# Weight slots loaded and split in halves, from the output projection on, in a two-layer trunk on eight cores

## Chip, cores and metric

The kernel runs on the 8 cores of one Trainium2 chip, all with the same program. The metric is device time of the slowest core, in microseconds. The profile is of one execution, and times within it count from its start.

## What is computed

A decoder trunk of two layers on 512 tokens of width 2048, all in float32. Cut to what matters (cos, sin: rotary tables):

```python
h = x
for i in range(2):
    u = rmsnorm(h, norm_g[i])
    if i == 0:
        y = mla_mixer(u, a_w_in, ..., a_w_out, cos, sin)   # (silu(gate) * attention) @ a_w_out
    else:
        b_gate, c_gate, hid, gate = split(u @ b_w_in, 4)   # b_w_in: 2048 x 8192
        t = causal_conv3(c_gate * hid)
        y = (silu(gate) * b_gate * t) @ b_w_out            # 2048 x 2048
    h = h + y
    e = rmsnorm(p[i] @ ple_w_proj[i], ple_norm_g[i])       # 256 x 2048
    h = h + sigmoid(h @ ple_w_gate[i] + ple_b_gate[i]) * e # 2048 x 2048
```

The attention is latent attention with 16 heads: x is projected to two latents of 512, from which queries, keys and values are made.

## The kernel before

**Tokens and precision.** Each core works on 64 tokens of its own and 2 before them (for the convolution), 66 in all, with latents and keys for all 512. Every core reads all weights. Each float32 operand is split into two fp32r parts, hi (rounded by a copy on ScalarE) and lo (the rest, by a subtract on the vector engine), and a product is three matmuls, hi*hi, hi*lo and lo*hi (`three`, line 601). Where only the 64 own tokens are wanted, hi and lo of the activations lie side by side, and two matmuls do (lines 668 and 669).

**Slots.** The weights come in 176 slots, numbered in the order of their use (`STAGES`, line 76): ckv 8, cq 4, gate 16, q 8, kv 7, e0 2, kv_last 1, then aout (output projection) 16 from slot 46, ple0 (gate of the embedding) 16, conv (input projection of layer two) 64, e1 2, bout 16, ple1 16. A slot is 128 partitions x 2048 columns of float32, 1 MiB (ckv 1152 columns, q 1536). A dense product of 512 output columns takes four slots, each of four pieces of 512 columns (`dense_slot`, line 651).

**The way of a slot.** SyncE loads it into a raw buffer (loop at line 512, usual load at line 549). ScalarE rounds it from there into `w_hi` (`prefetch`, line 1029; whole slots at line 1049, pieces at line 1044, the last slot's quarters at line 1039). The vector engine writes raw minus hi into `w_lo` (`prefetch`, line 1393; whole slots at line 1407, pieces at line 1399) and adds one to `weights_split` for each piece. TensorE waits for `weights_split` and multiplies. `w_hi` and `w_lo` are rings of 3 slots: ScalarE rounds slot s when TensorE has used slot s - 3 (`weights_used`, line 1034).

**Raw buffers.** Five buffers of `w_raw` are always there. Others lie over tensors that are dead by then (`EARLY`, line 89): latent_raw (2) and key_raw (2) from slots 51 to 54 on, and own_raw, query_raw and root_raw until slot 70 (`LENT_UNTIL`). So up to 12 buffers are in turn in the output projection, and 9 later. A slot takes the buffer whose last slot is oldest; `RAW_BEFORE[s]` is that slot, and SyncE requests s when `RAW_BEFORE[s]` is split in whole (line 522). SyncE's order is the order of the slots, so each wait also holds back all later loads. Slots 49, 51 to 54 and 56 wait for steps of the attention besides (lines 529 to 541).

**Pieces.** `PIECES` (line 202) says into how many pieces a slot is rounded and split: two for slot 36 (first of kv), 173 and 174, four for slot 175, one for the others. Slot 175 is also loaded in four quarters, each with a semaphore; all others (but ckv slot 0) are one DMA each. `SPLIT_COUNT` and `piece_count` turn pieces into counts of `weights_split`. TensorE's `dense_slot` waits piece by piece wherever a slot has several.

**Order of the work.** `UNITS` (line 181) lists the products of one slot each from aout on. ScalarE and the vector engine go through the same list with a lag of 2 units: first the tail of an earlier item (sigmoid, bank copies, residual, norms, the convolution), then `prefetch` up to two slots ahead (lines 1386 and 1852). SyncE's stores of the output stand behind all loads (line 550).

Of the kernel before, what the change touches and what calls it, by code (L numbers as in the profile page):

```python
# [56 lines left out]
KPS = SLOT // CHUNK  # L57
# [22 lines left out]
FIRST, WIDTH, STAGE_OF = {}, [], []  # L80
# [4 lines left out]
SLOTS = len(WIDTH)  # L85
# [7 lines left out]
TILE_RAW, TILES_LENT_UNTIL = ROOT_RAW + 1, FIRST["kv"]  # L93
EARLY.update({FIRST["cq"] + 1: TILE_RAW, FIRST["cq"] + 2: TILE_RAW + 1})
FRONT_RAW, FRONTS = TILE_RAW + 2, 4
RAW_BUFFER, RAW_LOADS, RAW_BEFORE, _last = [], [], [], {}
# [102 lines left out]
TAIL_LAG = 2  # L199


PIECES = {FIRST["kv"]: 2, SLOTS - 3: 2, SLOTS - 2: 2, SLOTS - 1: KPS}
LAST_ITEM, HALVES = ("ple1", CHUNKS - 1), 2
SPLIT_COUNT, _n = [], 0
for _s in range(SLOTS):
# [4 lines left out]
def piece_count(s, piece):  # L210

    return SPLIT_COUNT[s] - PIECES.get(s, 1) + piece + 1

# [44 lines left out]
def build(nc, A, out):  # L258
    ctx = ExitStack()
    with ctx:  # L260
# [3 lines left out]
        def sem(name):  # L264
            return ctx.enter_context(nc.semaphore(name))
# [115 lines left out]
        def sems(*names):  # L381
            return [sem(n) for n in names]
# [2 lines left out]
        raw_loaded = [sem(f"raw_loaded{i}") for i in range(FRONT_RAW + FRONTS)]  # L385
        half_loaded, half_hi, half_split, own_loaded = sems("half_loaded", "half_rounded", "half_split", "own_loaded")
        last_loaded = [sem(f"last_loaded{i}") for i in range(KPS)]
        weights_hi, weights_split, weights_used = sems("weights_hi", "weights_split", "weights_used")
        cols_loaded, pos_loaded, mask_loaded, p_loaded = sems("cols_loaded", "pos_loaded", "mask_loaded", "p_loaded")
        x_loaded = [sem(f"x_loaded{i}") for i in range(len(X_CHUNKS))]  # L390
# [99 lines left out]
        def pieces_of(s):  # L490
            width = SLOT // PIECES[s]
            return [slice(b * width, (b + 1) * width) for b in range(PIECES[s])]

# [6 lines left out]
        @block.sync  # L500
        def _(sp):
            def load_x(c):

                a, b = X_CHUNKS[c]
                to = N["x_head"] if b <= X_HEAD else B["x_rest"]
                sp.dma_start(to[:, a:b, :], A["x"][a:b].rearrange("k p n -> p k n")).then_inc(x_loaded[c], 16)

            load_x(0)
            sp.dma_start(raw_slot(0)[:, 0:CKV], A["w_ckv"][0][:, 0:CKV]).then_inc(half_loaded, 16)
            load_x(1)  # L510
            sp.dma_start(raw_slot(0)[:, CKV:], A["w_ckv"][0][:, CKV:]).then_inc(raw_loaded[RAW_BUFFER[0]], 16)
            for s in range(1, SLOTS):
                for c in X_BEFORE_SLOT.get(s, ()):
                    load_x(c)
                if s == 4:
                    sp.dma_start(p_raw[:], A["p"]).then_inc(p_loaded, 16)
                    sp.dma_start(mask[ROPE:], A["mask"]).then_inc(mask_loaded, 16)
                    sp.dma_start(edge[:], A["edge"]).then_inc(mask_loaded, 16)
                if s == OWN_COLUMNS_BEFORE:
                    sp.dma_start(x_own[:], A["x_own"]).then_inc(own_loaded, 16)  # L520
                if RAW_BEFORE[s] is not None:
                    sp.wait_ge(weights_split, SPLIT_COUNT[RAW_BEFORE[s]])
                first = EARLY.get(s)
                if first in (TILE_RAW, TILE_RAW + 1):

                    tiles = (first - TILE_RAW + 1) * X_HEAD
                    sp.wait_ge(weights_used, tiles // 2)
                    sp.wait_ge(own_copied, tiles // X_HEAD)
                if first == OWN_RAW:
                    sp.wait_ge(weights_used, slot_of("gate", CHUNKS - 1, SPC - 1) + 1)  # L530
                if first == QUERY_RAW:
                    sp.wait_ge(scores_done, LATE_Q_HEADS)
                if first in (LATENT, LATENT + 1):
                    sp.wait_ge(weights_used, KV_SLOT["k", GROUPS - 1] + 1)
                if first in (KEYS, KEYS + 1):

                    sp.wait_ge(scores_done, HEADS - 2 + 2 * (first - KEYS))
                if first == ROOT_RAW:

                    sp.wait_ge(r_spread, HEADS)  # L540
                    sp.wait_ge(scaled, HEADS)
                if s == SLOTS - 1:

                    for b in range(KPS):
                        w = slice(b * CHUNK, (b + 1) * CHUNK)
                        sp.dma_start(raw_slot(s)[:, w], A["w_" + STAGE_OF[s]][SOURCE[s]][:, w]).then_inc(last_loaded[b], 16)
                    continue
                src = A["w_" + STAGE_OF[s]][SOURCE.get(s, s - FIRST[STAGE_OF[s]])]
                sp.dma_start(raw_slot(s), src).then_inc(raw_loaded[RAW_BUFFER[s]], 16)
            for j in range(CHUNKS - 1):  # L550
                sp.wait_ge(out_ready, j + 1)
                sp.dma_start(out[j], out_sb[:, j % 2].rearrange("p k n -> p (k n)")).then_inc(stored[j % 2], 16)
            for half in range(HALVES):
                of = half_tiles(half)
                sp.wait_ge(out_ready, CHUNKS + half)
                sp.dma_start(out[CHUNKS - 1][:, of.start * OWN:of.stop * OWN],
                             out_sb[:, (CHUNKS - 1) % 2, of].rearrange("p k n -> p (k n)")).then_inc(stored[(CHUNKS - 1) % 2], 16)
            sp.wait_ge(stored[0], 16 * 2)
            sp.wait_ge(stored[1], 16 * (1 + HALVES))
# [466 lines left out]
        def _(act):  # L1026
            hi_next = [0]

            def prefetch(upto):

                for s in range(hi_next[0], min(upto + 1, SLOTS)):
                    if s >= RING:

                        act.wait_ge(weights_used, s - RING + 1)
                    if s == SLOTS - 1:
                        for b in range(KPS):
                            w = slice(b * CHUNK, (b + 1) * CHUNK)
                            act.wait_ge(last_loaded[b], 16)
                            act.activation(w_hi[:, s % RING, w], raw_slot(s)[:, w], ACT.Copy).then_inc(weights_hi, 1)
                        continue  # L1040
                    act.wait_ge(raw_loaded[RAW_BUFFER[s]], 16 * RAW_LOADS[s])
                    if s in PIECES:
                        for w in pieces_of(s):
                            act.activation(w_hi[:, s % RING, w], raw_slot(s)[:, w], ACT.Copy).then_inc(weights_hi, 1)
                        continue
                    if s == 0:
                        act.activation(w_hi[:, 0, CKV:2 * CKV], raw_slot(0)[:, CKV:], ACT.Copy).then_inc(weights_hi, 1)
                        continue
                    act.activation(w_hi[:, s % RING, 0:WIDTH[s]], raw_slot(s), ACT.Copy).then_inc(  # L1049
                        weights_hi, 1)  # L1050
                hi_next[0] = max(hi_next[0], min(upto + 1, SLOTS))
# [893 lines left out]
```

## Time and profile before

| what | us |
|---|---|
| median of 3 runs | 672.05 |
| their lowest and highest | 669.68, 687.36 |
| the profiled execution's own time | 668.39 |
| its span, slowest core (0) | 666.6 |
| spans of the 8 cores | 662.3 to 666.6 |

| engine | busy us | share |
|---|---|---|
| TensorE, matmuls | 608.3 | 91% |
| TensorE, weight loads | 446.5 | 67% |
| vector engine (DVE) | 528.2 | 79% |
| ScalarE (ACT) | 476.2 | 71% |
| GpSimd (POOL) | 48.3 | 7% |
| DMA queue of SyncE, share of 16 engines | 184.40 MB | 84.8% |

The span runs from the first to the last instruction on the slowest core; the execution's own time holds 1.8 us more. Matmuls overlap in the pipeline and their ends are modelled, so TensorE's share is no measure of how near it is to its peak. The shares are means over stages with different limits. A load's "us to landing" counts from its issue, the time behind other loads in the queue included. In rows of the trace L is a line of the kernel, SPq is SyncE's queue, and mean or median times of one instruction are in ns.

### The profile page before, as it was taken

The numbers are of one execution on the slowest core, as the hardware profiler recorded it, in microseconds if no ns is written. First come the engines' busy times: TensorE is split into PE (matmuls) and PEld (weight loads), VectorE is DVE, ScalarE is ACT, GpSimd is POOL, SyncE is SP. The second block draws the span as 40 slices with busy tenths as digits, with TensorE's granted clock in tenths as the row PEclk, the third lists the DMA queues.
The fourth block names the chain that finished last, engine by engine and source line by source line (L and its number), as shares of the span: only waits on it lengthen the run. The fifth ranks groups of instructions, "written<-read, shape, count | busy, mean of one in ns | idle before, by whom it ended". The sixth has DMA issues, their size and how long they took to land.

```text
span 666.6 us, 8532 instructions; the slowest of 8 cores (662.3 to 666.6 us)
## 1 busy us (share of the span) xinstructions
PE 608.3 (91%) x3308; PEld 446.5 (67%) x3308; DVE 528.2 (79%) x578; ACT 476.2 (71%) x531; POOL 48.3 (7%) x41
## 2 busy tenths in 40 slices
PE   8999999989999999999998978998989977877776
PEld 8998565777888887666665546666656555655555
DVE  4977989896555456789989989898898786888876
ACT  6875888876655557877688767777676668776585
POOL 0001100012112110100006500000000000000000
PEclk9999999999999999999999998998999989999998
DMA  8997999993111468799999999999999999999991
GB/s 243 312 328 268 270 331 314 303 310 131 64 64 65 128 190 263 219 308 337 301 315 323 323 329 319 331 343 343 337 339 332 336 342 337 336 340 339 338 313 44
DMA packets 29654, 185.09 MB, mean 278 GB/s; under 512 B 3312, under 2 KB 4336, under 8 KB 9264
## 3 DMA queue, kind: packets, MB, share of 16 engines
q1 hardware_dynamic: 29328, 184.40, 84.8%
q8 instruction: 26, 0.43, 0.3%
q10 hardware_dynamic: 288, 0.16, 0.1%
q14 instruction: 12, 0.10, 0.1%
HBM read 184.03 MB, written 0.52 MB: 277 GB/s over the span
## 4 chain that ended last, share of the span: by engine, by line
PE 51%; DVE 18%; DMA 18%; ACT 8%; issue 3%; POOL 0%; SPq 0%; ACTq 0%; DVEq 0%
PE banks L605 14%; PE banks L607 14%; PE banks L606 14%; DVE w_lo L1407 12%; DMA w_raw<-in_w_ple 7%; ACT w_hi L1049 5%; DMA w_raw<-in_w_e 4%; DMA w_raw<-in_w_bout 3%; DMA w_raw<-in_w_conv 3%; PE banks L827 2%; PE banks L668 2%; PE banks L669 2%; PE banks L792 1%; DMA ckv_raw<-in_w_ckv 1%; PE banks L970 1%
## 5 line engine op out<-in xcount | busy, mean ns | idle before, releaser
L1407 DVE TENSOR_TENSOR w_lo<-w_raw,w_hi 128x2048 fp32r<-128x2048 f32 (+2 forms) x100 | 220.7, 2219 | 48.3 <-ACT w_hi L1049 47.9
L1049 ACT ACTIVATE w_hi<-w_raw 128x2048 fp32r<-128x2048 f32 (+2 forms) x100 | 185.2, 1857 | 58.7 <-PE banks L607 28.7
L668 PE MATMUL banks<-w_hi,u_both 128*128 128x512 f32 x192 | 82.3, 429 | 29.2 <-DVE w_lo L1407 28.3
L669 PE MATMUL banks<-w_lo,u_both 128*128 128x512 f32 x192 | 79.1, 412 | 0.0
L1407 DVE TENSOR_TENSOR w_lo<-latent_raw,w_hi 128x2048 fp32r<-128x2048 f32 x27 | 61.7, 2290 | 11.0 <-ACT w_hi L1049 10.8
L668 PEld LDWEIGHTS banks<-w_hi,u_both 128*128 128x128 f32 x192 | 37.9, 197 | 47.7 <-DVE w_lo L1407 24.4
L1407 DVE TENSOR_TENSOR w_lo<-key_raw,w_hi 128x2048 fp32r<-128x2048 f32 x26 | 59.2, 2289 | 5.6 <-ACT w_hi L1049 5.4
L1049 ACT ACTIVATE w_hi<-latent_raw 128x2048 fp32r<-128x2048 f32 x27 | 51.7, 1914 | 16.7 <-PE banks L669 7.9
L1049 ACT ACTIVATE w_hi<-key_raw 128x2048 fp32r<-128x2048 f32 x26 | 49.7, 1916 | 19.2 <-PE banks L607 6.5
L605 PE MATMUL banks<-w_hi,u_hi 128*66 128x512 f32 x128 | 50.6, 395 | 2.4 <-DVE w_lo L1407 2.4
L607 PE MATMUL banks<-w_hi,u_lo 128*66 128x512 f32 x128 | 50.3, 393 | 0.0
L606 PE MATMUL banks<-w_lo,u_hi 128*66 128x512 f32 x128 | 50.2, 392 | 0.0
L669 PEld LDWEIGHTS banks<-w_lo,u_both 128*128 128x128 f32 x192 | 38.2, 199 | 7.3
L605 PE MATMUL banks<-w_hi,x_hi 128*128 128x288 f32 x128 | 38.0, 297 | 0.4 <-DVE w_lo L1474 0.4
L668 PE MATMUL banks<-w_hi,yc_both 128*128 128x512 f32 x64 | 27.5, 429 | 11.3 <-DVE w_lo L1407 8.1
L606 PE MATMUL banks<-w_lo,x_hi 128*128 128x288 f32 x128 | 37.8, 295 | 0.0
L607 PE MATMUL banks<-w_hi,x_lo 128*128 128x288 f32 x128 | 37.6, 294 | 0.0
L605 PE MATMUL banks<-w_hi,xo_hi 128*66 128x512 f32 x80 | 31.9, 399 | 0.9 <-DVE w_lo L1407 0.9
L607 PE MATMUL banks<-w_hi,xo_lo 128*66 128x512 f32 x80 | 31.5, 394 | 0.0
L606 PE MATMUL banks<-w_lo,xo_hi 128*66 128x512 f32 x80 | 31.4, 392 | 0.0
L605 PEld LDWEIGHTS banks<-w_hi,u_hi 128*66 128x66 f32 x128 | 17.5, 136 | 15.6 <-DVE w_lo L1407 2.5
L605 PE MATMUL banks<-w_hi,h_hi 128*66 128x512 f32 x64 | 25.3, 395 | 1.7 <-DVE w_lo L1407 1.7
(306 smaller groups left out, 1368.4 us busy)
## 6 DMA issues: line engine op xcount, KB each, us to landing
w_raw<-in_w_conv SPq DMA_DIRECT2D x36, 1024.0 KB, 12.8
w_raw<-in_w_ple SPq DMA_DIRECT2D x15, 1024.0 KB, 23.5
latent_raw<-in_w_conv SPq DMA_DIRECT2D x14, 1024.0 KB, 12.7
key_raw<-in_w_conv SPq DMA_DIRECT2D x14, 1024.0 KB, 13.8
w_raw<-in_w_gate SPq DMA_DIRECT2D x12, 1024.0 KB, 9.7
latent_raw<-in_w_ple SPq DMA_DIRECT2D x8, 1024.0 KB, 17.1
w_raw<-in_w_bout SPq DMA_DIRECT2D x8, 1024.0 KB, 24.4
w_raw<-in_w_aout SPq DMA_DIRECT2D x7, 1024.0 KB, 5.4
```

The lines of the kernel that those rows point to most:

```text
L605: pe.matmul(dst, sh, mh, start=start, stop=False)
L606: pe.matmul(dst, sh, ml, start=False, stop=False)
L607: return pe.matmul(dst, sl, mh, start=False, stop=stop)
L668: pe.matmul(dst, still[0][:, k, :], mh, start=k == 0, stop=False)
L669: mm = pe.matmul(dst, still[0][:, k, :], ml, start=False, stop=k == KT - 1)
L792: mm = pe.matmul(banks[:, SUMS_BANK, m:m + 1], squares[:, i, t * P:(t + 1) * P], ones[:, 0:1], start=True, stop=True)
L827: mm = pe.matmul(dst[:, 0:moving.shape[-1]], still, moving, start=m == 0, stop=m == len(products) - 1)
L970: mm = pe.matmul(banks[:, turn_bank(n), i * OWN:(i + 1) * OWN], src[:, i * P:(i + 1) * P], fold[:], start=True, stop=True)
L1049: act.activation(w_hi[:, s % RING, 0:WIDTH[s]], raw_slot(s), ACT.Copy).then_inc(weights_hi, 1)
L1407: dve.tensor_tensor(w_lo[:, s % RING, 0:WIDTH[s]], raw_slot(s), f32(w_hi[:, s % RING, 0:WIDTH[s]]), ALU.subtract).then_inc(weights_split, 1)
```

## The change

Slots 46 to 174 (`IN_HALVES`) are loaded as two DMAs of 1024 columns each, and all of them are rounded and split in two pieces. SyncE requests the first half when the first piece of the slot that had the buffer before is split, and the second half when the whole of it is. The first half counts on the buffer's `raw_loaded`, the second on a new semaphore `rest_loaded` of that buffer, and ScalarE waits for it ahead of the second piece. If the slot before isn't one of the halved ones, both requests wait for the whole of it. The early buffers' waits for the attention stay ahead of the first half. TensorE and the vector engine need no edit: they wait by `PIECES`.

```diff
-PIECES = {FIRST["kv"]: 2, SLOTS - 3: 2, SLOTS - 2: 2, SLOTS - 1: KPS}
+PIECES = {s: 2 for s in range(FIRST["aout"], SLOTS - 1)}
+PIECES.update({FIRST["kv"]: 2, SLOTS - 3: 2, SLOTS - 2: 2, SLOTS - 1: KPS})
+IN_HALVES = range(FIRST["aout"], SLOTS - 1)
+HALF_LOADS = [sum(RAW_BUFFER[r] == RAW_BUFFER[s] for r in IN_HALVES if r <= s) for s in range(SLOTS)]
...
+        rest_loaded = [sem(f"rest_loaded{i}") for i in range(TILE_RAW)]
...
-                if RAW_BEFORE[s] is not None:
-                    sp.wait_ge(weights_split, SPLIT_COUNT[RAW_BEFORE[s]])
+                before = RAW_BEFORE[s]
+                if before is not None:
+                    sp.wait_ge(weights_split, piece_count(before, 0) if s in IN_HALVES else SPLIT_COUNT[before])
...
+                if s in IN_HALVES:
+                    first_half, rest = pieces_of(s)
+                    sp.dma_start(raw_slot(s)[:, first_half], src[:, first_half]).then_inc(raw_loaded[RAW_BUFFER[s]], 16)
+                    if before is not None:
+                        sp.wait_ge(weights_split, SPLIT_COUNT[before])
+                    sp.dma_start(raw_slot(s)[:, rest], src[:, rest]).then_inc(rest_loaded[RAW_BUFFER[s]], 16)
+                    continue
                 sp.dma_start(raw_slot(s), src).then_inc(raw_loaded[RAW_BUFFER[s]], 16)
...
                     if s in PIECES:
-                        for w in pieces_of(s):
+                        for b, w in enumerate(pieces_of(s)):
+                            if b and s in IN_HALVES:
+                                act.wait_ge(rest_loaded[RAW_BUFFER[s]], 16 * HALF_LOADS[s])
                             act.activation(w_hi[:, s % RING, w], raw_slot(s)[:, w], ACT.Copy).then_inc(weights_hi, 1)
                         continue
```

## Rows read from the trace of the kernel before

**Rows 1.** The page's part 2, busy tenths in 40 slices

```profile
DVE  4977989896555456789989989898898786888876
...
DMA  8997999993111468799999999999999999999991
```

**Rows 2.** Windows: stretch, length, PE, PEld, DVE, ACT, POOL, clock, DMA, GB/s

```profile
200.00:250.00 50.00, 49.94 (x402) 44.18 (x399) 26.21 (x54) 28.52 (x56) 7.31 (x8) 1.00 0.43 127
250.00:286.00 36.00, 34.52 (x269) 25.82 (x268) 25.86 (x32) 28.20 (x39) 2.54 (x1) 1.00 0.79 239
290.00:500.00 210.00, 194.66 (x871) 124.26 (x870) 188.65 (x148) 155.10 (x116) 21.03 (x9) 0.98 1.00 328
500.00:648.00 148.00, 119.08 (x524) 85.07 (x524) 119.42 (x82) 103.62 (x78) 0.55 (x1) 0.97 1.00 335
320.00:350.00 30.00, 30.00 (x144) 18.20 (x143) 26.38 (x16) 23.16 (x19) 0.00 (x0) 1.00 0.99 307
350.00:380.00 30.00, 27.97 (x127) 16.18 (x126) 28.28 (x37) 23.86 (x29) 17.58 (x6) 1.00 1.00 322
```

**Rows 3.** Tile w_raw, loads issued in 185:240, 315:350 and 500:632, in that order

```profile
DMA to landing us min/median/max: 4.9/5.0/5.4
...
DMA to landing us min/median/max: 6.6/8.1/8.8
...
DMA to landing us min/median/max: 22.4/23.9/25.2
```

**Rows 4.** SyncE's waits (total, times, longest), and a step of the chain

```profile
SPq L549 <- DVE w_lo L1407: 510.9, 153, 21.1
...
590.45 24.15 DMA w_raw<-in_w_ple
```

**Rows 5.** Tile key_raw, 630.5 to 632.5: the last slot's four loads

```profile
L546 SPq DMA_DIRECT2D key_raw<-in_w_ple x4: 328/507/2135, 630.6 to 632.1; - x4
...
DMA to landing us min/median/max: 21.4/21.7/21.9
```

**Rows 6.** Lines 1407, 1399, 1049, 1044: ns min/median/max, starts, forms

```profile
L1407 DVE TENSOR_TENSOR w_lo<-latent_raw,w_hi x27: 2281/2292/2293, 284.9 to 648.7; 128x2048 fp32r<-128x2048 f32 x27
...
L1399 DVE TENSOR_TENSOR w_lo<-latent_raw,w_hi x2: 1217/1218/1218, 651.7 to 652.8; 128x1024 fp32r<-128x1024 f32 x2
...
L1049 ACT ACTIVATE w_hi<-latent_raw x27: 1896/1914/1932, 283.0 to 646.7; 128x2048 fp32r<-128x2048 f32 x27
...
L1044 ACT ACTIVATE w_hi<-latent_raw x2: 1105/1105/1105, 649.3 to 650.3; 128x1024 fp32r<-128x1024 f32 x2
```

**Rows 7.** Timeline: start, us, two half subtracts, then two half roundings

```profile
651.70 2.35 DVE L1399 TENSOR_TENSOR w_lo<-latent_raw,w_hi 128x1024 fp32r<-128x1024 f32 x2
...
649.31 2.05 ACT L1044 ACTIVATE w_hi<-latent_raw 128x1024 fp32r<-128x1024 f32 x2
```

**Rows 8.** Timeline 269 to 277: two requests of SyncE, then two subtracts

```profile
272.25 4.25 SPq L549 DMA_DIRECT2D w_raw<-in_w_aout  x2
...
269.93 2.29 DVE L1407 TENSOR_TENSOR w_lo<-w_raw,w_hi 128x2048 fp32r<-128x2048 f32 x1 [1.31 <-ACT w_hi L1049]
273.85 2.29 DVE L1407 TENSOR_TENSOR w_lo<-w_raw,w_hi 128x2048 fp32r<-128x2048 f32 x1 [1.62 <-ACT w_hi L1049]
```

**Rows 9.** Windows of core 0, as rows 2, in the first stages

```profile
20.00:30.00 10.00, 10.00 (x78) 10.00 (x77) 9.69 (x22) 7.58 (x16) 0.00 (x0) 1.00 0.99 316
100.00:110.00 10.00, 10.00 (x50) 6.11 (x49) 9.14 (x11) 9.40 (x13) 0.00 (x0) 1.00 0.99 335
```

**Rows 10.** Timeline of the last 25 us: ScalarE, then the vector engine

```profile
642.70 1.91 ACT L1049 ACTIVATE w_hi<-w_raw 128x2048 fp32r<-128x2048 f32 x1 [1.40 <-DMA w_raw<-in_w_ple]
...
646.73 1.93 ACT L1049 ACTIVATE w_hi<-latent_raw 128x2048 fp32r<-128x2048 f32 x1
...
653.95 2.20 ACT L1039 ACTIVATE w_hi<-key_raw 128x512 fp32r<-128x512 f32 x4 [0.21 <-PE banks L669]
...
648.69 2.29 DVE L1407 TENSOR_TENSOR w_lo<-latent_raw,w_hi 128x2048 fp32r<-128x2048 f32 x1 [0.85 <-ACT w_hi L1049]
```

## The prediction

> **What bounds the kernel now.** I read the slices of the span first. From the eighteenth slice on the DMA line shows 9 until the last slice but one, while the vector engine's line moves between 6 and 9 [rows 1]. The windows say the same in numbers. The DMA share is 0.43 from 200 to 250 us, 0.79 from 250 to 286, then 1.00 at 328 GB/s from 290 to 500 and 1.00 at 335 GB/s from 500 to 648 [rows 2]. So from about 286 us the weight stream runs without a gap, and its last bytes set the end.
>
> Next I looked for how early loads are requested. A load of 1 MiB takes 5.0 us from issue to landing where the queue is empty (185 to 240), 8.1 (6.6 at least) from 315 to 350, and 23.9 after 500 [rows 3]. At 335 GB/s one slot (1.049 MB) takes 3.13 us, so the queue is 2.6 slots deep in the shallowest of these stretches, and 7.6 after 500. It never runs dry after 286. The chain of waits shows steps such as 24.15 us of "DMA" behind the split that freed the buffer, five of them after 500 [rows 4]. Read alone, they suggest that an earlier request brings an earlier landing. It would not: nearly all of such a step is time behind other loads in a full queue. SyncE's 510.9 us of waiting for splits [rows 4] is for the same reason mostly idle time that costs nothing.
>
> Two places are left where an earlier request or a finer split can count: ahead of 286 us, where the queue does run dry, and behind the last landing. The last quarter is issued at 632.1 and lands up to 21.9 us later [rows 5], at 654.0; the span ends at 666.6. So 12.6 us follow the stream.
>
> **The change, part by part.** 129 slots (46 to 174) are now loaded as two DMAs of 512 KiB. 127 of them are newly rounded and split in two pieces, for slots 173 and 174 were that already.
>
> Vector engine: a subtract of 2048 columns takes 2.291 us, one of 1024 takes 1.218 [rows 6], so two are 0.145 dearer. By the timeline two halves, which overlap a little, run in 2.35 us [rows 7]: 0.06 dearer. I take 0.10 a slot, 13 us in all (7.6 to 18.4). ScalarE: 2 x 1.105 against 1.913, 0.30 a slot, 37 us at most; two halves in 2.05 us [rows 7], 0.14, is the lower end. The cover is the stream. One slot in 3.13 us is 9.6 slots in 30 us, which adds 1.4 us at most to the vector engine's 26.38 and 28.28 us of 30 [rows 2]. The highest becomes 29.7 of 30. ScalarE's 23.86 becomes 26.7. TensorE, 30.00 of 30 in 320 to 350, gets no more work and may begin at a half. Even if none of the 1.4 us were absorbed from 290 to 400 (35 slots), the splits would be 35 x 0.145 = 5.1 us late, against a queue of 6.6 us at its shallowest and 8.1 at the median [rows 3], which the earlier request of half a slot deepens by 1.2 us. On the path: 0, with the whole 18.4 us as the far end.
>
> Front: a first half is requested when the first half ahead of it is split, one subtract (1.2 us) sooner. That counts for slots whose buffer held an output projection slot. The first such request is at 272.25, as the subtract begun at 269.93 ends; the next is out by 276.50, after that of 273.85 [rows 8]. Earlier slots follow the attention's waits and move by nothing. While the queue runs dry between requests, the stream gains what the request gains, 1.2 us at most (not more, since a whole slot's bytes still wait for both pieces); none if the dearer rounding delays it. I take 0.8 us.
>
> Stream: the bytes are the same, the rows of a descriptor fall from 8 to 4 KB, and the DMAs double. No row of before has 4 KB rows. Two neighbours: from 20 to 30 us the queue moves x (2 KB rows) and ckv slots (4.6 KB rows) at 316 GB/s and share 0.99; from 100 to 110 it moves q slots (6 KB rows), and some with 8 KB, at 335 and 0.99 [rows 9]. The smaller rows are 6% slower, which over 358 us would be 21 us. But the stretches differ in more than row size, and 8 KB rows alone range from 307 to 335 GB/s at a share of 0.99 to 1.00 [rows 2]. I take 0.4%, 1.5 us, near the rate that 6 KB rows show, which is no lower than that of 8 KB. A gain is not excluded: 335 instead of 328 GB/s from 290 to 500 would be 4.4 us.
>
> SyncE issues 129 more DMAs of 0.33 us each, and waits 127 times more. Behind these stand only later loads and the stores of the output. With some ten loads outstanding an issue takes up to 2.1 us [rows 5], so SyncE may be held in the issue in place of the wait. With a full queue nobody waits for that. The new wait on ScalarE for a second half has sigmoids and bank copies behind it, but today's wait for the whole slot ends at the same landing.
>
> Tail: ScalarE rounds slot 171 from 642.70, loads a table, and starts slot 172 at 646.73; the vector engine splits it from 648.69, its next pieces begin at 651.70 [rows 7], and ScalarE begins the last slot's quarters at 653.95, released by TensorE [rows 10]. With halves slot 171's rounding begins 1.5 us before its last bytes land and ends 0.8 earlier (one piece of 1.105 after the landing in place of 1.913); the vector engine starts slot 172 after one piece instead of two, 0.8 sooner. Together 1.6; of this about 1.4 passes through, since the quarters' own landing at 654.0 and ScalarE's 2.20 us for them then bind. Bounds: 0 (another engine is late) and 2.3.
>
> Sum for an execution like the profiled one: 668.39 - 0.8 + 1.5 - 1.4 = 667.7 us. That one lies 1.3 us under the fastest of the three runs shown (669.68) and 3.7 under their median (672.05). I forecast for such runs, and add 1.3: **669.0**.
>
> A rule speaks against the change. From row to rate: an empty queue lands 1 MiB in 5.0 us, of which 3.13 are transfer, so 1.9 are latency [rows 3]; the gapless stream does not pay it, at 335 GB/s. The Trainium skill (DMA: Bandwidth & Descriptors, "Measured") tells authors to "Batch DMAs to ≥1 MiB for ≥75% of peak", and 512 KiB loads are under that. By that rule each additional DMA would expose its fixed part; what this would be by rows is the fifth rival below. The trace disagrees with the rule as far as queued loads go: the ckv slots are 576 KiB loads, and in 20 to 30 us the share stays at 0.99 [rows 9].
>
> **Rivals.** (1) The gaps in front close. From 250 to 286 the DMAs idle 0.21 x 36 = 7.6 us [rows 2]; if half requests kept the queue filled, all later landings would be up to 7.6 us earlier and the run near 669.0 - 6.8 = 662. For: half the releases come sooner, and each shifts the next. Against: requests before 272 wait for attention, and later ones shift by one subtract, not by the gap. (2) Row size counts. Half of the 6% between neighbours, 3% of 358 us, is 10.7 us instead of 1.5: 669.0 + 9.2 = 678, slower. It decides from the point at which the descriptors' own time, not the memory, sets the rate. Against: q's 6 KB rows go at the same 335 GB/s as 8 KB rows [rows 2, 9]. (3) The vector engine becomes the pacer from 350 on, where it would be busy 29.7 of 30 us. If it never catches up, the buffers fill with unsplit slots, the queue runs dry, and up to 18.4 us come on top, less the queue of 6.6: 681 to 687. It decides when the lag passes 6.6 us. (4) The change does less than it says: requests of a second half hold up the next first half, tail and front gain nothing: 671. (5) Each additional DMA pays its latency: 113 slots in the gapless part x 1.9 = 215 us, 884 us. The queue's overlap speaks against it.
>
> **Chances.** Forecast 0.58, (1) 0.10, (2) 0.16, (3) 0.06, (4) 0.07, (5) 0.01, unknown 0.02. The range takes in the first two rivals and the lower end of the third, and below it a stream a little faster than rival 1 needs: 659 to 682. Two per cent (13 us) is about what a measurement tells here from no change. Faster by more needs two gains at once: 0.02. Slower by more: (3), (5) and the far end of (2), 0.09. Within: 0.89.
>
> **What would show it.** Right: DMA share 1.00 from about 285 on at 328 to 338 GB/s; last landing within 2 us of 654; the stretch behind it about 11 us; request in front 1 us sooner; vector engine 8 to 18 us and ScalarE 18 to 37 us busier at the same span; a packet count up by 16,512 rows. Wrong: a rate under 325 after 500 (rival 2), a share under 0.97 between 340 and 450 with landing times of 5 us (rival 3), or a share over 0.9 between 250 and 286 (rival 1). A long share of ScalarE's waits for second halves ahead of 450 would refute my cover.

## The result, and the profile after

The changed kernel takes 680.22 us in the median (9 runs) against 669.75 for the kernel before (10 runs). In some executions the cores of one die run at a lower clock and take longer; they are left out of the ratio here and of the comparisons below. The ratio is 1.0152, with a 95% interval from 1.0122 to 1.0181. So the changed kernel is 10 us slower, which is clear of noise, though less than 2%. The profiled execution took 680.77 us and its slowest core 679.0.

The page of the changed kernel, TensorE's and the others' busy time, then three lines of the 40 slices and the packets:

```profile
PE 620.2 (91%) x3308; PEld 444.4 (65%) x3308; DVE 540.1 (80%) x705; ACT 493.2 (73%) x658; POOL 54.5 (8%) x41
...
DVE  4987989886555656999989989888787886879877
...
DMA  8998999983222489999999999999999999999991
GB/s 244 313 328 273 268 328 305 316 267 117 63 63 64 125 249 216 265 297 302 318 311 311 330 318 321 325 328 326 332 319 320 326 327 321 318 329 326 319 324 56
DMA packets 48233, 185.13 MB, mean 273 GB/s; under 512 B 5376, under 2 KB 6400, under 8 KB 44352
```

Against [rows 1] the DMA line is as full as before: 9 from the sixteenth slice to the last but one. The GB/s under it are what changed. The queue of SyncE has 47904 packets instead of 29328: 16512 more rows, as forecast, and 16 more small packets for each of the 129 added DMAs. The windows have it in one number for each stretch (columns as in [rows 2]):

```profile
250.00:286.00 36.00, 34.98 (x271) 26.29 (x270) 27.17 (x38) 29.37 (x46) 2.60 (x1) 1.00 0.92 237
290.00:500.00 210.00, 194.50 (x854) 121.11 (x853) 186.74 (x210) 156.50 (x180) 27.21 (x9) 0.97 1.00 317
500.00:648.00 148.00, 121.11 (x490) 79.58 (x489) 121.33 (x128) 107.03 (x116) 0.55 (x1) 0.95 1.00 324
...
350.00:380.00 30.00, 29.03 (x132) 16.84 (x131) 29.65 (x46) 25.23 (x39) 24.90 (x7) 1.00 1.01 311
```

317 GB/s instead of 328 from 290 to 500 us, 324 instead of 335 from 500 to 648, both at the same share of 1.00 [rows 2]. A full queue that moves fewer bytes: this is a rate, not a wait. The vector engine is busy 29.65 of 30 us from 350 to 380 (28.28 before), as near to its limit as forecast.

It did not bind, and the landing times say so. Here is the tile w_raw in the changed kernel, loads issued in 315:350 and in 500:650:

```profile
DMA to landing us min/median/max: 17.6/21.4/22.4
...
DMA to landing us min/median/max: 17.9/19.8/22.9
```

Where a load had taken 8.1 us to land [rows 3], it now takes 21.4: there are more bytes waiting than before, so no request came too late. After 500 it is 19.8 instead of 23.9, for a reason that the issue of the conv halves shows (ns min/median/max):

```profile
L556 SPq DMA_DIRECT2D w_raw<-in_w_conv x36: 327/1186/5014, 335.9 to 539.0; - x36
```

An issue takes 1.2 us in the median and up to 5.0, where 0.33 is usual: SyncE is held in the issue. After 300 us at most 13 loads are issued and not yet landed, on every core; 13 halves are 6.5 slots. Nobody waits for that, as the DMA share is 1.00.

The front, SyncE's requests (compare [rows 8]):

```profile
270.28 0.33 SPq L556 DMA_DIRECT2D w_raw<-in_w_aout  x1
271.42 0.33 SPq L559 DMA_DIRECT2D w_raw<-in_w_aout  x1
274.29 0.33 SPq L556 DMA_DIRECT2D w_raw<-in_w_aout  x1
```

The first request that a split releases goes out at 270.28 instead of 272.25, the next slot's at 274.29, where before both were out by 276.50. The tail, first the last slot's four loads, then ScalarE's four pieces of it (compare [rows 5, 10]):

```profile
L551 SPq DMA_DIRECT2D key_raw<-in_w_ple x4: 1052/1268/4397, 648.7 to 655.3; - x4
...
DMA to landing us min/median/max: 13.0/13.6/17.6
```

```profile
668.20 2.24 ACT L1051 ACTIVATE w_hi<-key_raw 128x512 fp32r<-128x512 f32 x4
```

The last quarter, issued at 655.3, lands 13.0 us later at 668.3, so 10.7 us follow it on this core instead of 12.6. ScalarE reaches the quarters at 668.20, about when the last of them lands.

The two added costs on the engines, by the largest group of each on the page (its figures behind the bar are us in all, then ns of one):

```profile
L1413 DVE TENSOR_TENSOR w_lo<-w_raw,w_hi 128x1024 fp32r<-128x1024 f32 x136 | 161.4, 1222 | 33.6 <-ACT w_hi L1058 32.5
L1058 ACT ACTIVATE w_hi<-w_raw 128x1024 fp32r<-128x1024 f32 x136 | 140.2, 1055 | 47.6 <-DMA w_raw<-in_w_conv 19.9
```

The vector engine's busy time rose from 528.2 to 540.1 us, ScalarE's from 476.2 to 493.2 (slowest core of each).

### The profile page after: what moved, and what is told of

It reads as the page before. It is cut to its first block, busy times and chain, and to the rows that moved or that the text cites. A ratio compares the mean times of both kernels' runs of the same rounds, so it can differ in the third digit from the quotient of the medians.

```text
span 679.0 us, 8915 instructions; the slowest of 8 cores (671.7 to 679.0 us)
## 1 busy us (share of the span) xinstructions
PE 620.2 (91%) x3308; PEld 444.4 (65%) x3308; DVE 540.1 (80%) x705; ACT 493.2 (73%) x658; POOL 54.5 (8%) x41
## 3 DMA queue, kind: packets, MB, share of 16 engines
q1 hardware_dynamic: 47904, 184.41, 86.6%
## 4 chain that ended last, share of the span: by engine, by line
PE 42%; DMA 30%; DVE 17%; ACT 6%; issue 3%; POOL 0%; SPq 0%; ACTq 0%; DVEq 0%
DMA w_raw<-in_w_conv 12%; PE banks L617 12%; PE banks L619 12%; PE banks L618 12%; DVE w_lo L1413 10%; DMA w_raw<-in_w_e 3%; DMA latent_raw<-in_w_bout 3%; DMA key_raw<-in_w_bout 3%; DMA w_raw<-in_w_ple 3%; DMA latent_raw<-in_w_conv 3%; DMA latent_raw<-in_w_ple 3%; ACT w_hi L1058 2%; PE banks L839 2%; ACT w_hi L1063 1%; DVE w_lo L1421 1%
## 5 line engine op out<-in xcount | busy, mean ns | idle before, releaser
L1413 DVE TENSOR_TENSOR w_lo<-w_raw,w_hi 128x1024 fp32r<-128x1024 f32 x136 | 161.4, 1222 | 33.6 <-ACT w_hi L1058 32.5
L1058 ACT ACTIVATE w_hi<-w_raw 128x1024 fp32r<-128x1024 f32 x136 | 140.2, 1055 | 47.6 <-DMA w_raw<-in_w_conv 19.9
L680 PE MATMUL banks<-w_hi,u_both 128*128 128x512 f32 x192 | 85.4, 445 | 28.5 <-DVE w_lo L1413 25.1
L681 PE MATMUL banks<-w_lo,u_both 128*128 128x512 f32 x192 | 78.6, 409 | 0.0
L1421 DVE TENSOR_TENSOR w_lo<-w_raw,w_hi 128x2048 fp32r<-128x2048 f32 (+2 forms) x32 | 66.0, 2072 | 13.5 <-ACT w_hi L1063 13.4
L1413 DVE TENSOR_TENSOR w_lo<-latent_raw,w_hi 128x1024 fp32r<-128x1024 f32 x56 | 66.8, 1221 | 9.5 <-ACT w_hi L1058 8.8
L1058 ACT ACTIVATE w_hi<-key_raw 128x1024 fp32r<-128x1024 f32 x54 | 55.8, 1058 | 23.9 <-DMA key_raw<-in_w_conv 10.3
L1413 DVE TENSOR_TENSOR w_lo<-key_raw,w_hi 128x1024 fp32r<-128x1024 f32 (+1 forms) x58 | 66.3, 1184 | 8.4 <-ACT w_hi L1058 8.1
L1058 ACT ACTIVATE w_hi<-latent_raw 128x1024 fp32r<-128x1024 f32 x56 | 57.7, 1059 | 14.2 <-DMA latent_raw<-in_w_conv 8.0
L1063 ACT ACTIVATE w_hi<-w_raw 128x2048 fp32r<-128x2048 f32 (+2 forms) x32 | 55.5, 1737 | 9.5 <-PE banks L619 9.5
L680 PE MATMUL banks<-w_hi,yc_both 128*128 128x512 f32 x64 | 29.0, 453 | 7.5 <-ACT squares L1249 3.3
## 6 DMA issues: line engine op xcount, KB each, us to landing
w_raw<-in_w_bout SPq DMA_DIRECT2D x16, 512.0 KB, 19.8
```

What stands on the lines that cost most here:

```text
L680: pe.matmul(dst, still[0][:, k, :], mh, start=k == 0, stop=False)
L681: mm = pe.matmul(dst, still[0][:, k, :], ml, start=False, stop=k == KT - 1)
L1413: dve.tensor_tensor(w_lo[:, s % RING, w], raw_slot(s)[:, w], f32(w_hi[:, s % RING, w]), ALU.subtract).then_inc(weights_split, 1)
L1421: dve.tensor_tensor(w_lo[:, s % RING, 0:WIDTH[s]], raw_slot(s), f32(w_hi[:, s % RING, 0:WIDTH[s]]), ALU.subtract).then_inc(weights_split, 1)
```

## The experiments

Each kernel is read by the four cores of the die with the higher clock: the median of their spans, and of that the median over the executions, beside the same number of the kernel before on the same chip. The GB/s are means over the same four cores of the traced execution, from window rows such as those shown below (over all eight for the first two lines, and over cores 0, 1, 4 and 5 for e1, e2 and e4). A kernel has 4 to 11 executions (g3 three); one of the kernel before beside e5 to e7, of 3304 us, is left out. Most scatter by 1 to 2 us about their median, so a difference under 2 us is at the edge of what the table tells.

```
kernel                      us     before there   difference   GB/s 286:350  350:500  500:640
before (first trace)        665.0*                                319.5      332.4    337.6
changed (first trace)       675.8*                     +10.8      305.1      324.5    326.5
e1_pieces_only              659.8   661.8          -2.0           323.0      333.0    339.0
e2_one_dma_4k               668.5   661.8          +6.7           318.8      329.0    331.0
e3_two_dmas_8k              800.2   661.8        +138.4           222.5      227.2      236.8
e4_halves_contiguous        663.0   661.8          +1.2           324.8      327.2    330.0
e5_after_again              675.6   664.8         +10.8           302.5      326.0    328.8
e6_late_requests            677.2   664.8         +12.4           308.5      325.0    330.0
e7_whole_rows_apart         665.9   664.8          +1.1           315.8      331.8    339.0
f1_after_third              678.5   665.9         +12.6           300.0      327.0    328.0
f2_contiguous_again         668.7   665.9          +2.8           312.2      326.5    331.2
f3_mixed                    664.0   665.9          -1.9           314.8      332.2    340.0
g1_padded                   670.5   665.5          +5.0           317.5      325.2    329.0
g2_pieces_again             667.0   665.5          +1.5           310.0      327.8    339.8
g3_before_traced            665.2   665.5          -0.3           316.0      331.5    340.0
g4_after_traced             678.5   665.5         +13.0           303.8      322.8    327.8
* median span of the 8 cores of the one traced execution
```

### The parts apart

My theory after the result: rows of 4 KB lower the rate of the full queue (R), and that is the whole loss. The rivals: the added pieces on the engines (V), the count of DMAs (C), and the layout, as a half's rows lie 8 KB apart in memory (L).

**e1_pieces_only**

```diff
-PIECES = {FIRST["kv"]: 2, SLOTS - 3: 2, SLOTS - 2: 2, SLOTS - 1: KPS}
+PIECES = {s: 2 for s in range(FIRST["aout"], SLOTS - 1)}
+PIECES.update({FIRST["kv"]: 2, SLOTS - 1: KPS})
```

> One part alone: slots 46 to 174 are rounded and split in two pieces, but loaded and requested as before (one DMA of 1 MiB, 8 KB rows, when the whole slot ahead is split). Theory R (row size: 4 KB rows lower the rate of the full queue by 3.3%, which is the whole loss) and every other theory of the loads: 666 to 670 us, the rate back at 328 and 335 GB/s, perhaps 1.5 us gained in the tail. Rival V (the vector engine's and ScalarE's 127 added pieces cost the time): 677 to 681 us, with the rate lower although the rows are long.

**e2_one_dma_4k** (slots from 46 on, their weights laid out as [slot, 2, 128, 1024]; ROWS_OF is 2)

```diff
-                sp.dma_start(raw_slot(s), src).then_inc(raw_loaded[RAW_BUFFER[s]], 16)
+                sp.dma_start(raw_slot(s).rearrange("p (a n) -> p a n", a=ROWS_OF),
+                             src.rearrange("a p n -> p a n")).then_inc(raw_loaded[RAW_BUFFER[s]], 16)
```

> The kernel before, with each slot from 46 on laid out in memory as two blocks of 128 rows of 4 KB, and still loaded by one DMA of 1 MiB; rounding and splitting whole. Theory R (row size): 678 to 682 us, rate near 317 and 324 GB/s. Rival C (the number of DMAs, with SyncE held in the issue at 13 outstanding loads, costs the rate): 668 to 671 us. Rival L (a half's rows lie 8 KB apart in memory, here they do not): 668 to 671 us.

**e3_two_dmas_8k** (slots 46 to 174; ScalarE waits for both)

```diff
-                sp.dma_start(raw_slot(s), src).then_inc(raw_loaded[RAW_BUFFER[s]], 16)
+                sp.dma_start(raw_slot(s)[0:P // 2], src[0:P // 2]).then_inc(raw_loaded[RAW_BUFFER[s]], 16)
+                sp.dma_start(raw_slot(s)[P // 2:], src[P // 2:]).then_inc(rest_loaded[RAW_BUFFER[s]], 16)
```

> The kernel before, with each slot from 46 to 174 loaded by two DMAs of 64 partitions with rows of 8 KB, both requested when the whole slot ahead is split; one rounding and one split. Theory R: 668 to 671 us at 328 and 335 GB/s. Rival C (the count of DMAs): 677 to 681 us at 317 and 324 GB/s.

**e4_halves_contiguous** (edit of the changed kernel, layout as in e2)

```diff
-                    sp.dma_start(raw_slot(s)[:, first_half], src[:, first_half]).then_inc(...)
+                    sp.dma_start(raw_slot(s)[:, first_half], src[0]).then_inc(...)
...
-                    sp.dma_start(raw_slot(s)[:, rest], src[:, rest]).then_inc(...)
+                    sp.dma_start(raw_slot(s)[:, rest], src[1]).then_inc(...)
```

> The changed kernel, with the two halves of a slot laid out in memory as two blocks, so that the 4 KB rows of one DMA follow each other without a hole. Theory R and rival C: as the changed kernel, 679 to 682 us. Rival L (the hole between rows costs the rate): 666 to 670 us.

Windows of one core at full clock (core 4) of these four, in this order: pieces only, one DMA with 4 KB rows, two DMAs of 64 partitions, halves as two blocks.

```profile
286.00:350.00 64.00, 64.00 (x306) 38.90 (x305) 58.40 (x65) 49.22 (x56) 0.00 (x0) 1.00 1.00 326
350.00:500.00 150.00, 137.65 (x611) 88.07 (x610) 142.58 (x164) 116.44 (x139) 27.18 (x9) 1.00 0.99 332
500.00:640.00 140.00, 116.94 (x491) 79.11 (x490) 115.86 (x122) 102.50 (x116) 0.55 (x1) 0.95 1.00 338
```

```profile
350.00:500.00 150.00, 135.04 (x584) 88.06 (x583) 136.45 (x111) 110.36 (x84) 18.67 (x9) 0.97 1.00 329
500.00:640.00 140.00, 112.19 (x490) 78.78 (x488) 112.20 (x77) 96.72 (x71) 2.70 (x1) 0.97 1.00 331
```

```profile
350.00:500.00 150.00, 99.52 (x391) 58.83 (x390) 89.93 (x78) 74.84 (x64) 11.84 (x9) 0.93 1.02 227
500.00:640.00 140.00, 93.79 (x353) 57.78 (x351) 77.93 (x51) 64.06 (x41) 0.00 (x0) 0.89 1.02 234
```

```profile
350.00:500.00 150.00, 139.58 (x605) 91.22 (x604) 140.57 (x164) 116.77 (x140) 27.19 (x9) 0.97 0.99 326
500.00:640.00 140.00, 117.66 (x484) 77.75 (x483) 116.90 (x121) 103.37 (x115) 4.87 (x1) 0.95 1.00 329
```

V falls. With all pieces and long rows the stream keeps 332 and 338 GB/s, though the vector engine is busy 142.58 of 150 us between 350 and 500; the kernel is 2.0 us faster than the one before, not slower. The second and the fourth block show that one DMA and two DMAs of 4 KB rows give nearly the same rate (329 and 331, 326 and 329), both under the 332 and 338 of the first: the count of DMAs is not what costs, the row is. So R holds, but only for a part. e4 has all of the change but the holes, and is 1.2 us slower than before, not some 10 as R said; L holds for the rest. How much the row alone costs is less sharp: e2 is 6.7 us slower than the kernel before, more than L and C said and less than R, and e4 is 3.2 us slower than e1, which differs from it by the loads and their requests. That makes 3 to 7 us; why one DMA with 4 KB rows costs more than two is not shown.

e3 does not test C. Two DMAs of 64 partitions run at 227 and 234 GB/s with the share at 1.02: the queue is full and moves far fewer bytes, and the kernel takes 138 us more. The Trainium skill (DMA: Bandwidth & Descriptors, "Rules for kernel authors") advises against two transfers to disjoint partition halves, as they share the same engines. The trace agrees with the advice: here the split lost some 30% of the rate (227 against 332 GB/s, 234 against 338).

### Requests and holes

**e5_after_again**: the changed kernel, unedited.

> The changed kernel once more, beside the kernel before, so that its rate is known on the chip on which the next three run. Undisturbed cores: 11 to 14 us over those of the kernel before. Rates of 315 to 319 GB/s from 290 to 500 us and 324 to 329 from 500 to 640.

**e6_late_requests**

```diff
-                    sp.wait_ge(weights_split, piece_count(before, 0) if s in IN_HALVES else SPLIT_COUNT[before])
+                    sp.wait_ge(weights_split, SPLIT_COUNT[before])
```

> The changed kernel with one edit: both halves of a slot are requested when the whole slot ahead is split. Theory L (the 4 KB rows with 4 KB of hole between them cost the rate): within 1.5 us of the changed kernel, the early request being worth little beside a full queue. Rival E (the early half requests interleave the slots' addresses or hold SyncE in the issue, and that costs the rate): 8 to 12 us faster than the changed kernel.

**e7_whole_rows_apart** (edit of the kernel before; layout [pair of slots, 128, 4096])

```diff
+                if s >= FIRST["aout"]:
+                    n = SOURCE.get(s, s - FIRST[STAGE_OF[s]])
+                    src = A["w_" + STAGE_OF[s]][n // 2][:, n % 2 * SLOT:(n % 2 + 1) * SLOT]
```

> The kernel before, with one edit to the memory layout: two slots lie side by side in rows of 16 KB, so that each load of 1 MiB reads 128 rows of 8 KB with 8 KB between them. One DMA, whole rounding and splitting. Theory L (holes between rows, whatever their length): 8 to 14 us slower than the kernel before. Rival R2 (rows of 4 KB count, holes matter only for these): within 2 us of the kernel before.

Windows of core 6 with 8 KB rows 16 KB apart:

```profile
286.00:350.00 64.00, 63.78 (x305) 38.67 (x304) 56.90 (x41) 46.81 (x31) 0.00 (x0) 1.00 0.99 318
...
500.00:640.00 140.00, 115.01 (x504) 82.74 (x502) 117.91 (x80) 100.61 (x73) 2.53 (x1) 0.96 1.00 339
```

The early requests are worth about 1.6 us (12.4 against 10.8 over the kernel before), which is within the scatter, and don't harm. Rows of 8 KB bear holes: 318 and 339 GB/s, 1.1 us over the kernel before, inside what these readings scatter. So it is the two together, short rows and their distance from one to the next.

**s1_stream** and **s2_stream** compute nothing. They load slots of 1 MiB into eight buffers, in seven stretches each, and their output is a copy of weights. The loop of s2 is shown; s1 waits in the same way, and loads a slot by one or two DMAs (16 KB rows: two slots by one DMA of 2 MiB). Each kernel ran once, with its stretches in one order.

```python
for i in range(N):                                  # N = 24 slots to a stretch
    b = i % BUFFERS                                 # 8 buffers
    wait(b)                                         # the load before into this buffer has landed
    for h in range(SLOT // cols):                   # cols: length of a row; pitch: row to row
        m, part = divmod(at * each + i * each + h, pitch // cols)
        sp.dma_start(raw[:, b, h * cols:(h + 1) * cols],
                     src_at[m % blocks][:, part * cols:(part + 1) * cols]).then_inc(loaded[b][h], 16)
```

> Nothing but loads: each core streams slots of 1 MiB into 8 buffers, up to 8 of them under way, in seven stretches of 24 slots: whole rows of 8 KB, two halves with 4 KB holes, two halves without holes, one DMA with 4 KB rows, whole rows again, one DMA of 2 MiB with 16 KB rows, one DMA with 2 KB rows. It computes nothing and its output is a copy of weights. Theory L: the stretch with holes is about 3% slower than whole rows, halves without holes within 1 to 2% of whole rows. Rival R (row size alone): the stretches with 4 KB rows are equally slow, and 16 KB rows faster than 8 KB.

> Nothing but loads, as in the first kernel of this kind, in seven stretches of 24 MiB, named by row length and distance from row to row: 8 in 16 KB, 4 in 4, 4 in 8, 8 in 8, 4 in 16, 4 in 12, 2 in 8. It computes nothing and its output is a copy of weights. Theory H (holes cost when rows are 4 KB): 8 in 16 equals 8 in 8, 4 in 4 about 3% slower, 4 in 8 and 4 in 16 about 10% slower. Rival P (only distances that are a power of two are slow): 4 in 12 as fast as 4 in 4. Rival G (every hole costs): 4 in 12 as slow as 4 in 8, and 8 in 16 slower than 8 in 8.

First kernel, core 3: its columns are stretch, length, POOL, clock, DMA share, GB/s. The rows are halves apart (begin, then the rest), halves without holes, one DMA with 4 KB rows, whole rows, 16 KB rows, 2 KB rows.

```profile
80.00:100.00 20.00, 0.00 (x0) 1.00 0.91 222
110.00:160.00 50.00, 0.00 (x0) 1.00 1.00 319
200.00:235.00 35.00, 0.00 (x0) 1.00 1.00 328
270.00:315.00 45.00, 0.00 (x0) 1.00 1.00 331
345.00:395.00 50.00, 0.00 (x0) 1.00 1.00 346
410.00:470.00 60.00, 0.00 (x0) 1.00 0.99 335
490.00:550.00 60.00, 0.00 (x0) 1.00 1.01 313
```

Second kernel, core 3: 4 KB rows 4 apart, 8 apart (begin, then the rest), 8 KB rows 8 apart, 4 KB rows 16 apart, 12 apart.

```profile
85.00:150.00 65.00, 0.00 (x0) 1.00 1.00 325
162.00:172.00 10.00, 0.00 (x0) 1.00 0.96 276
...
182.00:235.00 53.00, 0.00 (x0) 1.00 1.00 326
...
255.00:310.00 55.00, 0.00 (x0) 1.00 1.00 334
...
330.00:395.00 65.00, 0.00 (x0) 1.00 1.00 323
405.00:470.00 65.00, 0.00 (x0) 1.00 1.00 337
```

Each 24 MiB took, from the first issue to the last landing, in the median of the eight cores: in the first kernel 85.3 us for halves apart, 79.8 without holes, 77.7 for one DMA with 4 KB rows, 75.6 for whole rows, 76.8 for 16 KB rows, 82.2 for 2 KB rows; in the second 80.5 for 4 in 4, 83.7 for 4 in 8, 76.7 for 8 in 8, 82.4 for 4 in 16, 78.0 for 4 in 12 and 85.2 for 2 in 8. Halves apart are 13% slower than whole rows and halves without holes 6%, where I had expected 3 and 1 to 2. So rows of 4 KB cost 3 to 6% even in line, longer rows than 8 KB give nothing, and a distance of 8 or 16 KB costs 2 to 7% on top. At a distance of 12 KB that second loss is absent, hole or not.

Three things in these numbers are not explained. In the first kernel over half of the second loss sits in the first 20 us of the stretch: 245 GB/s in the mean of the cores for halves apart, 297 for halves without holes. In the second kernel it doesn't: 4 in 8 began with 271 GB/s, 4 in 4 with 280. Rows of 4 KB at a distance of 12 KB were faster than in line, 78.0 against 80.5 us. And 8 in 16, the first stretch of the second kernel, took 79.1 us against 76.7 for 8 in 8, though I had expected them to be equal. A first stretch is slow by itself, since whole rows in line took 78.6 us as the first of the first kernel and 75.6 as its fifth; so for rows of 8 KB with holes the kernel e7 is the evidence, not this stretch.

### On one chip

**f1_after_third**: the changed kernel, unedited.

> The changed kernel once more, on one chip with the next two, to read the layout of the halves side by side. Undisturbed cores 10 to 12 us over those of the kernel before.

**f2_contiguous_again**: the kernel of e4.

> The changed kernel with the halves of a slot laid out in memory as two blocks, on the same chip as the changed kernel. Theory H (4 KB rows with 4 KB holes cost most of the loss): undisturbed cores 0 to 3 us over those of the kernel before, and 8 to 11 us under those of the changed kernel. Rival (the chip made the difference in the first comparison): within 3 us of the changed kernel.

**f3_mixed** (the halves that are left lie in memory as two blocks)

```diff
-IN_HALVES = range(FIRST["aout"], SLOTS - 1)
+IN_HALVES = [*range(FIRST["aout"], FIRST["ple0"]), *range(SLOTS - 5, SLOTS - 1)]
```

> The changed kernel with one DMA of 8 KB rows for slots 62 to 170, halves as two blocks in memory for slots 46 to 61 and 171 to 174, and two pieces of rounding and splitting from 46 on. Theory: the stream's rate of the kernel before, a front about 1 us earlier and a tail 1.5 to 2.5 us shorter: undisturbed cores 2 to 4 us under those of the kernel before. Rival (the two small gains don't add, or mixed loads disturb the queue): no better than the kernel before.

**g1_padded** (edit of the changed kernel's layout alone)

```diff
+    for k in ("w_aout", "w_ple0", "w_conv", "w_e1", "w_bout", "w_ple1"):
+        shared[k] = np.pad(shared[k], ((0, 0), (0, 0), (0, SLOT // 2)))
```

> The changed kernel with one edit to the memory layout: each row of a slot is padded from 8 to 12 KB, so that the 4 KB rows of a half have 8 KB of hole between them instead of 4. Theory P (4 KB rows are slow where their distance is 8 KB, a power of two, not for the hole itself): as with halves laid out as two blocks, 1 to 4 us over the kernel before on undisturbed cores. Rival G (every hole costs 4 KB rows): 10 us over or more.

**g2_pieces_again**: the kernel of e1.

> Rounding and splitting in two pieces from slot 46 on, loads as in the kernel before, once more and in more rounds. Theory: undisturbed cores 1.5 to 2.5 us under those of the kernel before, all of it behind the last landing.

**g3_before_traced** and **g4_after_traced**: the two kernels, unedited.

> The kernel before, unedited, for a trace on the same chip as the two others: 328 to 331 GB/s from 290 to 500 us and 335 to 340 from 500 to 640.

> The changed kernel, unedited, beside the padded one on the same chip: undisturbed cores 10 to 13 us over the kernel before, 317 to 322 GB/s from 290 to 500 us and 324 to 330 from 500 to 640.

Windows of core 2 on this chip: the kernel before, the changed one, rows padded to 12 KB, halves as two blocks.

```profile
286.00:350.00 64.00, 64.00 (x304) 38.82 (x305) 56.93 (x40) 46.83 (x31) 0.00 (x0) 1.00 0.98 316
350.00:500.00 150.00, 138.38 (x588) 90.85 (x587) 132.93 (x106) 109.64 (x87) 18.68 (x9) 0.93 1.00 333
500.00:640.00 140.00, 117.42 (x513) 84.41 (x512) 119.77 (x85) 102.11 (x75) 2.53 (x1) 0.96 1.00 341
```

```profile
286.00:350.00 64.00, 64.00 (x299) 38.81 (x298) 58.09 (x63) 48.20 (x52) 0.00 (x0) 0.96 1.00 305
350.00:500.00 150.00, 140.46 (x597) 89.69 (x595) 135.58 (x155) 113.98 (x136) 25.38 (x9) 0.93 1.00 324
500.00:640.00 140.00, 114.01 (x473) 75.21 (x472) 116.40 (x126) 103.22 (x114) 3.73 (x1) 0.96 1.01 330
```

```profile
286.00:350.00 64.00, 64.00 (x299) 38.79 (x298) 57.61 (x63) 47.43 (x52) 0.00 (x0) 0.97 0.98 315
350.00:500.00 150.00, 142.58 (x600) 93.57 (x598) 139.02 (x162) 118.00 (x142) 27.20 (x9) 0.90 0.99 326
500.00:640.00 140.00, 119.58 (x484) 81.78 (x484) 118.41 (x124) 102.55 (x113) 0.55 (x1) 0.90 1.00 329
```

```profile
286.00:350.00 64.00, 64.00 (x294) 38.76 (x293) 57.40 (x62) 46.72 (x50) 0.00 (x0) 0.93 0.99 314
...
500.00:640.00 140.00, 118.91 (x479) 80.95 (x477) 117.00 (x125) 102.35 (x112) 0.55 (x1) 0.92 1.00 331
```

The last column separates the two causes by place, the share beside it being 0.98 to 1.01 throughout. From 500 us on, all three kernels with 4 KB rows run at 329 to 331 GB/s against 341, wherever their rows lie: that is the row. From 286 to 350 only the distance of 8 KB is slow: 305 against 314 to 316. The table has it for four cores: 303.8 and 300.0 against 312.2, 317.5 and 316.0. Padding, which leaves the holes and makes them wider, takes 8.0 of 13.0 us back; two blocks take 9.8 of 12.6. The padded kernel is 5.0 us over the kernel before, where I had expected 1 to 4, and far from the 10 or more of a cost for every hole. So for short rows a distance of 8 KB (and, in the loads alone, of 16) costs where one of 12 doesn't, and it is not the hole. Whether the rule is powers of two or multiples of 8 KB these runs don't tell: a distance of 24 KB was not tried, and rows in line, 4 KB apart, are a power of two without this loss.

The Trainium skill (DMA: Bandwidth & Descriptors, "Latency and other measured facts") tells of such a loss for rows at large powers of two, from 512 KiB on, and that padding by 4 KiB restored the rate; its mechanism is called an inference there. The runs here show a loss at a distance of 8 KB that 4 KB of padding mostly removes; whether it is the same effect they don't show.

f3_mixed is 1.9 us under the kernel before, where 2 to 4 were expected. The pieces alone gave -2.0 in e1 and +1.5 in g2, where 1.5 to 2.5 us less were expected and the executions of the edited kernel scatter from 663.9 to 678.2. So a gain of some 0.3% by either edit is at the edge of what these runs can tell, and it is not shown.

## Why the prediction was wrong

The measured 680.2 us lies within the range that I gave, but I forecast 669.0, no change that counts, and the kernel is slower beyond its interval. The step that failed is the term for the stream. By the steps:

- **What bounds the kernel: right.** The stream is gapless after 286 us, and the whole loss is its own: the last landing moved from 653.7 to 665.2 us (median of eight cores), the span from 665.0 to 675.8.
- **Stream: the step that failed.** I took 0.4%, 1.5 us, for 4 KB rows. From the rates of all cores it is 64 x (1 - 305.1/319.5) = 2.9 us, 150 x (1 - 324.5/332.4) = 3.6 and 140 x (1 - 326.5/337.6) = 4.6, in sum 11.1 us. The bound of 21 us held it, and rival 2 (3%, 10.7 us; 0.16) had its size, in part by luck: it named the length of the rows alone, which costs 3 to 7 us, and the rest is their distance. The stated sign of rival 2, under 325 GB/s after 500, was met on the slowest core (324) and narrowly missed in the mean of all (326.5). My reason for the low value was wrong: 6 KB rows at the rate of 8 KB rows say little on 4 KB. The row of 20 to 30 us, 316 GB/s [rows 9], was the nearer neighbour. And I saw no second cause: I counted the length of rows and not their distance, which no row of the trace shows but the diff does (a half of a row of 8 KB).
- **The decision point of rival 2: open.** I wrote that row size decides once the descriptors' own time sets the rate. What the runs show is the rate by row length and distance; what in the memory or the DMA engines makes it they don't show.
- **Front: right in kind, larger.** The first request that a split releases was 2.0 us earlier, not 1.2; a first piece is also rounded 0.8 us sooner (1.105 us instead of 1.913), which my term left out. The last landing of the output projection came 1.2 us earlier in the median (289.5 against 290.7); 0.8 was forecast. The DMA share from 250 to 286 rose from 0.79 to 0.92, over the 0.9 that I had named as the sign of rival 1, but the gaps did not turn into 7.6 us: the eight cores moved 250 GB/s there in the mean instead of 238, some 0.4 MB more, or 1.3 us at 335 GB/s. A share over 0.9 was a poor sign.
- **Tail: right in sign, size as core is read.** 12.6 to 10.7 us on the slowest cores is 1.9; over all eight cores' medians it is 11.3 to 10.6. Forecast 1.4.
- **Vector engine right, ScalarE just under its range.** +11.9 and +17.0 us against 8 to 18 and 18 to 37. They were covered, as forecast; e1 shows that without the 4 KB rows they are covered too. In g2 the cover was thin: from 286 to 350 the DMA share was 0.94 to 0.96 on the four cores and the rate 310.0 GB/s, against 0.97 to 0.99 and 316.0 in g3, at a granted clock of 0.91 to 0.93 against 0.96 to 1.00.
- **SyncE: right.** It was held in the issue, and nobody waited. Of the waits for second halves that I named as a refutation there were few: ScalarE waited for loads of conv 6.5 us in all from 286 to 450, where it had not waited for loads before.
- **Rival 5, each DMA pays its latency: refuted.** The kernel takes 680 us, not 884, and e2 and e4 have one and two DMAs a slot and 331.0 and 330.0 GB/s after 500. The Trainium skill's rule of 1 MiB to a DMA (DMA: Bandwidth & Descriptors, "Measured"), which stands there beside figures of DMAs issued from GpSimd, is not what cost here.

Open: why the distance of 8 KB costs most where the gapless stretch begins, at 286 us, as in the first stream kernel. It is not the layout alone: in the first trace of the changed kernel core 2 moved 325 GB/s from 286 to 350, where the other seven moved 299 to 304 with the same rows, and it was done first, after 671.7 us. That the others run in step and meet in the same part of the memory would fit; it was not tried.

## What to carry to other kernels

Where DMA engines are full, ask of each edit to a load what it does to the length of a row and to the distance between rows, before asking what it does to the time of the request: behind a full queue an earlier request gains nothing, and a shorter row slows all that follows. To split a slot for the engines, split the work on it and leave the load whole. If a half must be loaded by itself, store the halves as blocks, or pad the rows; 12 KB from row to row is the distance that was tried here.

## What the runs showed of the hardware

- At a share of 1.00 from 500 to 640 us, rows of 8 KB moved 338 to 340 GB/s a core with all eight cores loading, rows of 4 KB 329 to 331 in blocks or 12 KB apart. In the loads alone 24 MiB took 76.8 us with 16 KB rows and 75.6 with 8 KB.
- From 286 to 350 us, rows of 4 KB at a distance of 8 KB moved 300 to 309 GB/s, at 12 KB 317.5 and in blocks 312 to 325. Rows of 8 KB moved 315.8 at a distance of 16 KB, and 316.0 and 319.5 in line in the two traces of the kernel before.
- Two DMAs of 64 partitions with 8 KB rows moved 222 to 237 GB/s (e3) where one of 128 moved 320 to 338 (first trace), with DMA shares of 1.02 and 1.00: the share says that the engines hold packets, not how many bytes move.
- SyncE had at most 13 loads of 512 KiB outstanding; an issue then took 1.2 us in the median and up to 5.0, instead of 0.33.
